# Modulation inside the RWKV projection's stage, and the context's projections without the columns that no state reads

## The chip, the core and the metric

One core of a Trainium2 chip runs the whole program. The metric is the device time of one execution, in microseconds (us). TensorE is called PE, VectorE DVE, ScalarE ACT, GpSimd POOL; SP is the engine that only issues transfers. An instruction of the DMA kind is issued by SP or POOL and carried out by 16 DMA engines.

## The reference

One layer of a transformer-like block over 2048 latent tokens and 256 context tokens, D = 1024, in float32. What matters here is its beginning:

```python
mod = silu(c) @ w_mod + b_mod          # 6 vectors of D: sh1 sc1 g1 sh2 sc2 g2
modc = silu(c_ctx) @ w_mod + b_mod     # the same for the context
h = layer_norm(x) * (1 + sc1) + sh1
hc = layer_norm(ctx) * (1 + csc1) + csh1
p, pc = h @ w_in, hc @ w_in            # columns: HGRN q i zf zb g (512 each), then RWKV r k v (512 each) and low-rank parts
```

From p and pc two recurrences run, HGRN2 and RWKV-7, in both directions. The latent scans start from the state that the context's scans end in; of the context nothing else is used, since with one layer no output is wanted for it. A state is fed by k, v and the decays. The query q and gate g of HGRN, and r and the gate's low-rank columns of RWKV, only form outputs. After the scans come a readout (with g1), a mixture of experts (with sc2, sh2, g2) and the last layer norm.

## The kernel before

The program is a row of seven stages with a barrier between them: `modulation`, `rw_projection`, `hg_projection_and_prep`, `scans`, `readout`, `experts`, `combine`. In a stage each engine runs its own list of instructions and waits on semaphores; the order in each list is the order of the code.

**modulation** (lines 124 to 228). SP loads c, c_ctx and the HGRN lower-bound logits `lbl` (4-byte elements scattered over partitions), then all of w_mod, 24 MB, in three parts b of 8 transfers of 1 MB, then the bias rows (L160), zeros for the borders of the scratch tensors `rw_lat` and `rw_ctx` (L164 to L167) and 8448 rows of 12 bytes for `row_list` (L170). PE multiplies each part as its eight transfers have landed (L226): 32 matmuls with the two silu columns as weights. DVE adds the bias (L216), and SP stores the 12288 sums for both inputs to `s_mod` in DRAM (L173).

**rw_projection**. SP first reads scale and shift back as columns (L549); PE, ACT and DVE wait for them through `cols_ready`. Then come 9 groups of 256 tokens, group 0 the context. For each group DVE normalises x (L645 to L655, with a power on POOL, L577), PE turns it into 16 tiles (L707), ACT and DVE apply scale and shift while they copy the tiles to `hT` (L616, L665), and PE forms 14 outputs of 128 x 256 from `hT` and the RWKV weights `w_rw`, 8 matmuls each (L721). Two PSUM banks take turns: DVE copies the even outputs (L675), ACT the odd ones (L625). PE's list is turn(0), turn(1), products(0), turn(2), products(1), and so on. Before output o PE waits until the bank's engine has copied output o - 2:

```python
freed, each = (s["dve_freed"], s["act_freed"])[o % 2], 7
wait(pe, freed, each * g + o // 2)
```

POOL stores `hT` (L582) and the 14 outputs (L591). SP loads the HGRN weights `w_hg`, 10 MB, for the next stage (L566).

**hg_projection_and_prep**. Group by group PE forms the HGRN outputs from `hT`: q (4 outputs of 128 x 256, L874), z (8, the decays of both directions), i and g (2 each, 128 x 512, L871). Between them stand the small matmuls of the RWKV preparation (L1089 to L1120), two halves of 128 tokens a group, whose shifted inputs DVE builds first (`shift`, L1136 to L1153, 14 tiles at once) from what SP loads out of `rw_ctx` or `rw_lat` (L956). The streams are merged by a written time for each step; four PSUM banks hold HGRN outputs until DVE has read them.

Each float32 matmul instruction leaves two records in the trace.

## Time and profile before

| | us |
|---|---|
| time, median of 3 runs | 4923.35 (4911.92 to 4924.96) |
| the profiled execution, its own time | 4895.91 |
| its span, first to last instruction | 4894.1 |
| modulation, until rw_projection's first instruction | 94.87 |
| rw_projection, until the next stage's first instruction | 635.78 |
| PE busy in the span | 4312.2 (88%) |

The profiled execution took 4895.91 us, 1.8 us more than its span and 27.4 us less than the median of the runs. A timeline row gives the start and the duration of an instruction or of several merged ones, and in brackets how long its engine had been idle and whose signal ended that. "Busy" PE time counts matmuls. The DMA share is the mean busy share of 16 engines and can pass 1 where transfers overlap in an engine.

### The profile page before, as it was taken

What the parts mean: (1) busy time and instruction counts of PE and PEld (TensorE: products, weight loads), DVE (VectorE), ACT (ScalarE), POOL (GpSimd) and SP (SyncE); (2) the same over time, 40 slices, a digit from 0 to 9 for tenths busy, and PEclk for the clock granted to TensorE, in tenths of its full rate; (3) what the DMA queues carried; (4) which work ended last, traced back from release to release, by engine and by line L of the source; (5) the groups of instructions that cost most, each with busy time, mean ns of one, the idle gap of its engine ahead of it and who ended that gap; (6) DMA issues with size and microseconds to landing.
All of it is one profiled execution on the core that took longest, in us unless ns stands there. A gap on an engine that the chain in (4) does not pass through costs nothing. (4 is left out here: it accounts for less than half of the span.)

```text
span 4894.1 us, 124383 instructions
## 1 busy us (share of the span) xinstructions
PE 4312.2 (88%) x47746; PEld 2948.8 (60%) x47746; DVE 2182.8 (45%) x4021; ACT 1217.1 (25%) x3134; POOL 1545.0 (32%) x1931
## 2 busy tenths in 40 slices
PE   2999979999978989888988895877699999998997
PEld 0777856667658888888888884444333333333333
DVE  1111156767756555555555554888311111111115
ACT  0000034444434343433333332332000000000000
POOL 0000001110116565665656563443422222221220
PEclk7999989999989999999999997988799999999999
DMA  9411155665642322222232324442675899999877
GB/s 291 175 64 55 46 155 187 202 209 184 205 160 78 98 77 85 83 75 88 76 98 77 98 76 145 143 139 95 252 309 223 356 389 395 388 395 417 330 287 292
DMA packets 321434, 917.01 MB, mean 187 GB/s; under 512 B 72528, under 2 KB 171216, under 8 KB 271600
## 3 DMA queue, kind: packets, MB, share of 16 engines
...
## 5 line engine op out<-in xcount | busy, mean ns | idle before, releaser
L2490 PE MATMUL exp_gate_up<-exp_w_gate,exp_rows_and_rowsT 128*64 128x512 f32 x1664 | 739.9, 602 | 43.9 <-DMA exp_w_up<-in_moe_w_up_dram 42.9
L2490 PE MATMUL exp_gate_up<-exp_w_up,exp_rows_and_rowsT 128*64 128x512 f32 x1664 | 740.6, 602 | 0.0
L2490 PEld LDWEIGHTS exp_gate_up<-exp_w_gate,exp_rows_and_rowsT 128*64 128x64 f32 x1664 | 229.0, 139 | 528.1 <-issue 527.9
L1554 POOL TENSOR_TENSOR rw_A_level<-rw_A_rho_beta,const_level_masks 128x256 f32<-128x256 f32 x432 | 370.6, 877 | 459.8 <-DVE rw_A_rho_beta L1570 335.7
L721 PE MATMUL rwp_product<-rwp_hT,rwp_w_rw 128*128 128x256 f32 (+1 forms) x2016 | 443.5, 383 | 0.0
L721 PEld LDWEIGHTS rwp_product<-rwp_hT,rwp_w_rw 128*128 128x128 f32 (+1 forms) x2016 | 380.8, 189 | 60.9
L874 PE MATMUL hgp_product<-hgp_hT,const_w_hg 128*128 128x256 f32 x1728 | 393.7, 383 | 15.8 <-DMA hgp_hT<-s_hT 15.8
L2441 DVE TENSOR_TENSOR exp_hidden<-exp_hidden,exp_gate_up 64x512 f32<-64x512 f32 x104 | 71.9, 692 | 741.6 <-ACT exp_hidden L2422 741.6
L2515 PE MATMUL exp_down<-exp_w_down,exp_hiddenT 128*64 128x512 f32 x1664 | 380.0, 598 | 1.3
L874 PEld LDWEIGHTS hgp_product<-hgp_hT,const_w_hg 128*128 128x128 f32 x1728 | 326.6, 192 | 70.4 <-DMA hgp_hT<-s_hT 16.2
L1585 DVE TENSOR_TENSOR rw_inverse<-rw_inverse,rw_inverse_bank 128x512 f32<-128x512 f32 x288 | 196.9, 684 | 308.1 <-PE rw_inverse_bank L1464 307.4
L2422 ACT ACTIVATE exp_hidden<-exp_gate_up 64x512 f32<-64x512 f32 x104 | 61.2, 588 | 966.3 <-PE exp_gate_up L2490 966.3
L2399 POOL DMA_INDIRECT s_yb<-exp_out,exp_row_slot x104 | 103.5, 996 | 622.3 <-PE exp_rows_turned L2475 496.2
L1461 PE MATMUL rw_inverse_bank<-rw_inverse,rw_X 64*64 64x64 f32 x5760 | 240.1, 221 | 43.9 <-issue 25.9
L871 PE MATMUL hgp_product<-const_w_hg,hgp_hT 128*128 128x512 f32 x576 | 253.9, 596 | 2.0 <-DVEq L859 2.0
L2044 PE MATMUL read_projected<-read_w_out,read_mixT 128*128 128x512 f32 x512 | 237.9, 625 | 4.0 <-DVE read_w_out L1909 2.3
L1514 ACT ACTIVATE rw_X<-rw_inverse_bank 128x256 f32<-128x256 f32 x360 | 135.2, 380 | 419.4 <-PE rw_inverse_bank L1453 413.5
L1461 PEld LDWEIGHTS rw_inverse_bank<-rw_inverse,rw_X 64*64 64x64 f32 x5760 | 201.8, 135 | 61.3 <-issue 51.9
L1453 PE MATMUL rw_inverse_bank<-rw_inverse,rw_A_level 64*64 64x64 f32 x5760 | 217.3, 222 | 22.9 <-issue 11.2
L406 POOL TENSOR_TENSOR hg_scaled_qk<-hg_qkf,hg_exponent 128x256 f32<-128x256 f32 x252 | 194.6, 772 | 128.5 <-PE hg_score_psum L424 72.1
L2515 PEld LDWEIGHTS exp_down<-exp_w_down,exp_hiddenT 128*64 128x64 f32 x1664 | 121.1, 136 | 184.9 <-issue 178.7
L2490 PEld LDWEIGHTS exp_gate_up<-exp_w_up,exp_rows_and_rowsT 128*64 128x64 f32 x1664 | 229.3, 139 | 0.0
...
## 6 DMA issues: line engine op xcount, KB each, us to landing
exp_w_gate<-in_moe_w_gate_dram SPq DMA_DIRECT2D x208, 1024.0 KB
exp_w_up<-in_moe_w_up_dram SPq DMA_DIRECT2D x208, 1024.0 KB
exp_w_down<-in_moe_w_down_dram SPq DMA_DIRECT2D x104, 2048.0 KB
...
```

Source lines behind the costliest of these rows:

```text
L406: nc.gpsimd.tensor_tensor(zk, level_views(k, d, l)[1], dk, ALU.mult)
L721: mm = nc.tensor.matmul(mp[o % 2][0:width, 0:GROUP], w_in[:, k, c0 - 5 * D_HG:c0 - 5 * D_HG + width], hT[b][:, k, :], start=(k == 0), stop ...
L871: mm = nc.tensor.matmul(self.mp[o % 4][:], self.hT[b][:, k, j * P:(j + 1) * P], self.w[:, k, c0:c0 + D_HG], start=(k == 0), stop=(k == KD ...
L874: mm = nc.tensor.matmul(self.mp[o % 4][:, 0:GROUP], self.w[:, k, c0:c0 + P], self.hT[b][:, k, :], start=(k == 0), stop=(k == KD - 1))
L1453: i = nc.tensor.matmul(self.pa[d][q, 0, j, :], self.al[d][l % 2][q, j, :], self.rt[u][d][q, 1, j, :], start=True, stop=True)
L1461: i = nc.tensor.matmul(self.pa[d][q, 0, j, :], self.x[d][q, j, :], self.rt[u][d][q, 0, j, :], start=True, stop=True)
L1514: nc.scalar.activation(self.x[d][:], self.pa[d][:, 0], ACT.Copy).then_inc(s["x_ready"], 1)
L1554: nc.gpsimd.tensor_tensor(self.al[d][l % 2][:], self.ar[u][d][:, :, 0, :], self.K["lvc"][:, d, l, :].unsqueeze(1).broadcast_to([P, NPAIR, ...
L1585: V.tensor_tensor(rt[:], rt[:], self.pa[d][:], ALU.add).then_inc(s["r_ready"], 1)
L2044: mm = self.nc.tensor.matmul(self.py[j][:], self.mT[:, k, :], self.w_out[:, k, j * 512:(j + 1) * 512], start=(k == 0), stop=(k == KD - 1))
L2490: i = nc.tensor.matmul(pgu[u][q:q + BLK], xT[:, k, r * BLK:(r + 1) * BLK], w[r][:, k, :], start=(k == 0), stop=(k == KD - 1))
L2515: i = nc.tensor.matmul(pd[u][c * 64 + x:c * 64 + x + BLK], hT[u][:, k, x:x + BLK], wd[r][:, k, c * 512:(c + 1) * 512], start=(k == 0), sto ...
```

## The change

The stage `modulation` is gone; a class `Modulation` adds its steps to the lists of `rw_projection`. Its weights go, one part of 8 MB at a time, into the memory of `w_hg`, which the HGRN weights fill later. Part 0 (sh1 and sc1 for both inputs) is multiplied after turn(0), turned into columns on PE, and given to `cols` without DRAM; parts 1 and 2 are multiplied after products(0) and products(1), their sums stored by POOL ahead of group 7. Each part's load waits until the part before it is multiplied, and `w_hg`'s load until the third is. In group 0 the r outputs (o < 4) and the gate's low-rank output (o = 13) are not computed, stored or loaded; nor are q and g of HGRN, for which DVE writes zeros. Context loads of the preparation bring 8 and 1 tiles where it was 12 and 2; the others are set to zero once.

```diff
-def modulation(nc, A, S, K):
...
+class Modulation:
...
+        self.w = area[:].rearrange("p k c -> p (k c)")[:, 0:KD * 2 * D].rearrange("p (k c) -> p k c", k=KD)
...
+    def load_w(self, sp, b):
+        if b > 0:
+            sp.wait_ge(self.s["part_done"], b)
+        for k in range(KD):
+            sp.dma_start(self.w[:, k, :], self.A["w_mod"][0, k * P:(k + 1) * P, b * 2 * D:(b + 1) * 2 * D]).then_inc(self.got[k // 2], 16)
+
+    def load_rest(self, sp):
+        A, S, s = self.A, self.S, self.s
+        for r in range(2):
+            sp.dma_start(self.bias[:, r].rearrange("p j k -> p (j k)"), A["b_mod"][0, 0:2 * D].rearrange("(c p) -> p c", p=P)).then_inc(s["bias_loaded"], 16)
+        for d in range(2):
+            for l in range(2):
+                sp.dma_start(self.lbl[:, d, l, :], A["hg_lb_logits"][d, l].rearrange("(h p) -> p h", p=P)).then_inc(s["lb_loaded"], 16)
...
+    def store(self, pool):
+        s = self.s
+        pool.wait_ge(s["rows_added"], 8)
+        for j in range(4):
+            pool.dma_start(self.places(self.S["mod"])[j][:, 1:3], self.row[32 * j:32 * j + 2]).then_inc(s["rows_stored"], 16)
...
+    def dve_start(self, dve):
+        nc, s, K = self.nc, self.s, self.K
+        o = Order(dve, s["mod_order"])
+        dve.wait_ge(s["sigmoid_done"], 1)
+        nc.vector.tensor_tensor(self.cs[:].rearrange("p k r -> p r k"), self.cols[:], self.sg[:], ALU.mult).then_inc(s["silu_done"], 1)
+        dve.wait_ge(s["lb_loaded"], 64)
...
+    def dve_rows(self, dve, b):
+        nc, s = self.nc, self.s
+        if b == 1:
+            dve.wait_ge(s["row_bias_loaded"], 16 * 8)
+        dve.wait_ge(s["part_done"], b + 1)
+        for j in range(4):
...
+    def pe(self, pe, b):
...
+        for k in range(KD):
+            if k % 2 == 0:
+                pe.wait_ge(self.got[k // 2], 32 * (b + 1))
+            for j in range(4):
+                mm = nc.tensor.matmul(self.acc[32 * j:32 * j + 2, :], self.cs[:, k, :], self.w[:, k, j * 512:(j + 1) * 512],
+                                      start=(k == 0), stop=(k == KD - 1))
+        mm.then_inc(s["part_done"], 1)
...
+        dead = lambda g, o: isinstance(g, int) and g == 0 and (o < 4 or o == NO - 1)
...
+                mod.load_w(sp, 1)
+                mod.pads(sp)
+                mod.load_w(sp, 2)
+                load_x(3, 1)
+                load_x(4, 0)
+                sp.wait_ge(mod.s["part_done"], 3)
                 for k in range(KD):
                     sp.dma_start(K["w_hg"][:, k, :], A["w_in"][0, k * P:(k + 1) * P, 0:5 * D_HG]).then_inc(s["hg_w_loaded"], 16)
...
-                    for lo, hi, rows in ((0, 12, P), (12, 14, GATE_LORA)):
+                    for lo, hi, rows in ((4, 12, P), (12, 13, GATE_LORA)) if ctx_group else ((0, 12, P), (12, 14, GATE_LORA)):
...
+                mod.store(pool)
                 stores(NG - 2, 1)
...
+                    if isinstance(g, int) and g == 0:
+                        mod.dve_copy(dve)
+                        mod.dve_columns(dve, cols, s["cols_ready"])
+                        dve.wait_ge(s["cols_ready"], 1)
                     turn(g, b, half, row)
...
+                mod.dve_start(dve)
                 ahead(0, 0, 0, 0)
                 ahead(1, 1, 0, 1)
                 outputs(0, 0, 0)
+                mod.dve_rows(dve, 1)
                 ahead(2, 0, 1, 1)
                 outputs(1, 1, 0)
+                mod.dve_rows(dve, 2)
...
+                        if dead(g, o):
+                            if o < NO - 1:
+                                pe.sem_inc(s["product_done"], 1)
+                            continue
...
-                pe.wait_ge(s["cols_ready"], 1)
+                        mm.then_inc(s["product_done"], 2 if dead(g, o + 1) else 1)
+
+                pe.wait_ge(mod.s["ident_ready"], 1)
                 turn(0, 0)
+                mod.pe(pe, 0)
+                mod.pe_turn(pe)
                 turn(1, 1)
                 products(0, 0)
+                mod.pe(pe, 1)
                 turn(2, 0)
                 products(1, 1)
+                mod.pe(pe, 2)
...
+def unused(g, kind):
+
+    return isinstance(g, int) and g == 0 and kind in "qg"
...
+                if unused(g, kind):
+                    nc.vector.memset(self.qo[:, :, j, :], 0.0).then_inc(s["q_ready"], 1)
...
+            if unused(g, kind):
+                if kind == "q":
+                    pe.sem_inc(s["product_done"], 1)
+                continue
...
-STAGES = [modulation, rw_projection, hg_projection_and_prep, scans, readout, experts, combine]
+STAGES = [rw_projection, hg_projection_and_prep, scans, readout, experts, combine]
```

The transfers that SP queues first. Before, from the logits to the store of the sums (`mod_w` is w_mod, `mod_row` the bias rows):

```order
L154 DMA mod_lb_logits<-in_hg_lb_logits_dram 128x4x1 x4
L157 DMA mod_w<-in_w_mod_dram 128x2048 x24
L160 DMA mod_row<-in_b_mod_dram 1x3x512 x8
L164 DMA s_rw_lat<-mod_zeros 128x14x64
L165 DMA s_rw_lat<-mod_zeros 128x14x64
L166 DMA s_rw_ctx<-mod_zeros 128x14x1
L167 DMA s_rw_ctx<-mod_zeros 128x14x1
L170 DMA s_row_list<-mod_spare_rows 128x66x3
L173 DMA s_mod<-mod_row 6x1x512 x4
```

Now, from the start to the second part of w_mod (`const_w_hg<-in_w_mod_dram` is w_mod in `w_hg`'s memory):

```order
L153 DMA rwp_c_cols<-in_c_dram 128x8x1
L154 DMA rwp_c_cols<-in_c_ctx_dram 128x8x1
L612 DMA rwp_x<-in_ctx_dram 128x1024 x2
L160 DMA const_w_hg<-in_w_mod_dram 128x2048 x8
L165 DMA rwp_mod_bias<-in_b_mod_dram 128x16x1 x2
L168 DMA rwp_lb_logits<-in_hg_lb_logits_dram 128x4x1 x4
L622 DMA rwp_w_rw<-in_w_in_dram 128x768 x8
L612 DMA rwp_x<-in_x_dram 128x1024 x2
L622 DMA rwp_w_rw<-in_w_in_dram 128x960 x8
L612 DMA rwp_x<-in_x_dram 128x1024 x2
L160 DMA const_w_hg<-in_w_mod_dram 128x2048 x8
L174 DMA rwp_mod_row<-in_b_mod_dram 1x2x512 x8
```

The logits stood ahead of the first weights and stand behind the first part of them now, with the bias columns, and ahead of the RWKV weights.

DVE's list at the start, with what each row waits for. Before, up to the first sums:

```order
L201 TENSOR_TENSOR mod_lb_max<-mod_lb_logits 128x8 [waits mod_inputs_loaded]
L202 TENSOR_TENSOR mod_lb_logits<-mod_lb_logits,mod_lb_max 128x2x4 [waits mod_dve_order]
L203 TENSOR_TENSOR mod_lb_logits<-mod_lb_logits,mod_lb_max 128x2x4 [waits mod_dve_order]
L205 TENSOR_TENSOR mod_c_silu<-mod_c_cols,mod_c_sig 128x2x8 [waits mod_sigmoid_done]
L207 TENSOR_TENSOR mod_lb_sum<-mod_lb_exp 128x8 [waits mod_lb_exp_done]
L208 RECIPROCAL mod_lb_sum<-mod_lb_sum 128x8 [waits mod_dve_order]
L209 TENSOR_TENSOR const_lb<-mod_lb_exp,mod_lb_sum 128x8 [waits mod_dve_order]
L210 TENSOR_TENSOR const_one_minus_lb<-mod_lb_exp,mod_lb_sum 128x8
L216 TENSOR_TENSOR mod_row<-mod_acc,mod_row 2x512 [waits mod_k_tile_used,mod_bias_loaded]
```

Now, up to the first normalisation (`rwp_x` is the context's rows):

```order
L224 TENSOR_TENSOR rwp_c_silu<-rwp_c_cols,rwp_c_sig 128x2x8 [waits rwp_sigmoid_done]
L227 TENSOR_TENSOR rwp_lb_max<-rwp_lb_logits 128x8 [waits rwp_lb_loaded]
L228 TENSOR_TENSOR rwp_lb_logits<-rwp_lb_logits,rwp_lb_max 128x2x4 [waits rwp_mod_order]
L229 TENSOR_TENSOR rwp_lb_logits<-rwp_lb_logits,rwp_lb_max 128x2x4 [waits rwp_mod_order]
L231 TENSOR_TENSOR rwp_lb_sum<-rwp_lb_exp 128x8 [waits rwp_lb_exp_done]
L232 RECIPROCAL rwp_lb_sum<-rwp_lb_sum 128x8 [waits rwp_mod_order]
L233 TENSOR_TENSOR const_lb<-rwp_lb_exp,rwp_lb_sum 128x8 [waits rwp_mod_order]
L234 TENSOR_TENSOR const_one_minus_lb<-rwp_lb_exp,rwp_lb_sum 128x8
L719 BN_STATS rwp_stats<-rwp_x 128x6 [waits rwp_x_loaded0]
```

The wait for the logits came first on DVE and stands now between the silu and group 0's normalisation, for which PE's turn(0) waits.

PE's list in group 0 of the HGRN stage. Before, from its first product:

```order
L874 MATMUL hgp_product<-hgp_hT,const_w_hg 128x256 x8
L1089 MATMUL prep_bank<-prep_tanh_w,prep_low_rank_w 128x128 x8
L1089 MATMUL prep_bank<-prep_mixed,prep_low_rank_w 128x128 x4
L1094 MATMUL prep_bank<-prep_gate_w,prep_sig_gate 128x512
L874 MATMUL hgp_product<-hgp_hT,const_w_hg 128x256 x8
L1099 MATMUL prep_bank<-prep_t,prep_head_blocks 128x512
L1103 MATMUL prep_bank<-const_ident,prep_mixed 128x128 x4
L874 MATMUL hgp_product<-hgp_hT,const_w_hg 128x256 x24
L1113 MATMUL prep_bank<-const_ident,prep_decay 128x128 x4
L1113 MATMUL prep_bank<-const_ident,prep_inv_decay 128x128 x4
L874 MATMUL hgp_product<-hgp_hT,const_w_hg 128x256 x8
```

Now, from its first instruction:

```order
L1201 MATMUL prep_bank<-prep_tanh_w,prep_low_rank_w 128x128 x8
L1201 MATMUL prep_bank<-prep_mixed,prep_low_rank_w 128x128 x4
L1206 MATMUL prep_bank<-prep_gate_w,prep_sig_gate 128x512
L1211 MATMUL prep_bank<-prep_t,prep_head_blocks 128x512
L1215 MATMUL prep_bank<-const_ident,prep_mixed 128x128 x4
L983 MATMUL hgp_product<-hgp_hT,const_w_hg 128x256 x8
L1225 MATMUL prep_bank<-const_ident,prep_decay 128x128 x4
L1225 MATMUL prep_bank<-const_ident,prep_inv_decay 128x128 x4
L983 MATMUL hgp_product<-hgp_hT,const_w_hg 128x256 x8
```

The four q outputs that stood at the head, after the low-rank matmuls and ahead of the first z are gone; the first product is z now. At the group's end the row `hgp_product<-const_w_hg,hgp_hT 128x512 x16` (g) is gone too.

## Rows read from the trace of the kernel before

**Rows 1.** The page: the span, TensorE's busy tenths in 40 slices.

```profile
span 4894.1 us, 124383 instructions
PE   2999979999978989888988895877699999998997
```

**Rows 2.** Timeline of the SP queue: start us, duration us, engine, line, operation, count.

```profile
2.07 2.47 SPq L154 DMA_DIRECT2D mod_lb_logits<-in_hg_lb_logits_dram  x4
...
4.59 37.56 SPq L157 DMA_DIRECT2D mod_w<-in_w_mod_dram  x24
42.19 7.72 SPq L160 DMA_DIRECT2D mod_row<-in_b_mod_dram  x8
```

**Rows 3.** Busy time of two stretches: five engines' busy us, granted clock, DMA share, GB/s.

```profile
2.00:6.45 4.45, 0.00 (x0) 0.00 (x0) 0.00 (x0) 0.24 (x1) 0.88 (x6) 1.00 0.69 28
71.00:90.50 19.50, 5.92 (x52) 1.10 (x44) 5.87 (x9) 0.00 (x0) 0.00 (x0) 0.76 1.67 8
```

**Rows 4.** Timeline of 0 to 150 us; in brackets the idle time before, and its releaser.

```profile
6.45 0.17 DVE L201 TENSOR_TENSOR mod_lb_max<-mod_lb_logits 128x8 f32<-128x8 f32 x1 [6.45 <-DMA mod_lb_logits<-in_hg_lb_logits_dram]
...
8.75 0.16 DVE L210 TENSOR_TENSOR const_one_minus_lb<-mod_lb_exp,mod_lb_sum 128x8 f32<-128x8 f32 x1
...
27.36 8.69 PE L226 MATMUL mod_acc<-mod_w,mod_c_silu 128*2 128x512 f32 x64 [27.36 <-DMA mod_w<-in_w_mod_dram]
...
47.14 9.04 PE L226 MATMUL mod_acc<-mod_w,mod_c_silu 128*2 128x512 f32 x64 [11.08 <-DMA mod_w<-in_w_mod_dram]
47.95 0.15 PEld L226 LDWEIGHTS mod_acc<-mod_w,mod_c_silu 128*2 128x2 f32 x4 [0.70 <-issue]
...
51.72 0.10 PEld L226 LDWEIGHTS mod_acc<-mod_w,mod_c_silu 128*2 128x2 f32 x4 [0.33 <-issue]
...
68.54 5.72 DVE L216 TENSOR_TENSOR mod_row<-mod_acc,mod_row 2x512 f32<-2x512 f32 x8 [59.63 <-DMA mod_row<-in_b_mod_dram]
```

**Rows 5.** The same timeline from 102 to 125 us, first group's normalisation to first products.

```profile
102.86 0.69 DVE L645 BATCH_NORM_STATS2 rwp_stats<-rwp_x 128x6 f32<-128x512 f32 x1 [3.34 <-DMA rwp_x<-in_ctx_dram]
...
107.41 3.65 PE L707 MATMUL rwp_turned<-const_ident,rwp_x 128*128 128x128 f32 x16 [30.49 <-DVE rwp_x L655]
...
110.24 2.64 DVE L665 TENSOR_SCALAR rwp_hT<-rwp_turned,rwp_mod_cols 128x128 f32<-128x128 f32 x8 [2.10 <-PE rwp_turned L707]
...
118.65 3.68 PE L707 MATMUL rwp_turned<-const_ident,rwp_x 128*128 128x128 f32 x16 [7.60 <-DVE rwp_x L655]
...
121.52 2.64 DVE L665 TENSOR_SCALAR rwp_hT<-rwp_turned,rwp_mod_cols 128x128 f32<-128x128 f32 x8 [2.03 <-PE rwp_turned L707]
```

**Rows 6.** Timelines of TensorE alone and of VectorE alone, 118 to 310 us.

```profile
122.12 48.89 PE L721 MATMUL rwp_product<-rwp_hT,rwp_w_rw 128*128 128x256 f32 x224
175.61 3.67 PE L707 MATMUL rwp_turned<-const_ident,rwp_x 128*128 128x128 f32 x16 [4.59 <-DVE rwp_x L655]
...
174.74 1.69 DVE L655 TENSOR_SCALAR rwp_x<-rwp_x,rwp_mean_var,rwp_rstd 128x1024 f32<-128x1024 f32 x2 [3.60 <-POOL rwp_rstd L577]
```

**Rows 7.** Timeline of TensorE, start of the HGRN projection and preparation stage.

```profile
658.87 2.42 PE L1089 MATMUL prep_bank<-prep_tanh_w,prep_low_rank_w 32*128 32x128 f32 x13 [12.28 <-ACT prep_tanh_w L1017]
...
664.75 5.73 PE L874 MATMUL hgp_product<-hgp_hT,const_w_hg 128*128 128x256 f32 x16
...
730.24 13.90 PE L871 MATMUL hgp_product<-const_w_hg,hgp_hT 128*128 128x512 f32 x32
...
747.52 1.37 PE L1089 MATMUL prep_bank<-prep_tanh_w,prep_low_rank_w 32*128 32x128 f32 x13
```

**Rows 8.** Timelines of VectorE (first three) and GpSimd (last) in that stage.

```profile
650.12 2.03 DVE L1136 TENSOR_TENSOR prep_mixed<-prep_raw 128x1792 f32<-128x1792 f32 x1 [28.19 <-DMA prep_raw<-s_rw_ctx]
...
672.79 0.42 DVE L835 TENSOR_TENSOR hgp_q_out<-hgp_product,hgp_sig 128x256 f32<-128x256 f32 x1 [7.19 <-ACT hgp_sig L814]
...
735.31 2.02 DVE L1153 TENSOR_TENSOR prep_mixed<-prep_mixed,prep_raw 128x1792 f32<-128x1792 f32 x1 [0.24 <-DVE prep_bonus L1220]
...
690.34 2.21 POOL L779 DMA_DIRECT2D s_hg_in<-hgp_q_out  x4 [51.40 <-DVE hgp_q_out L835]
```

More of the change, by code:

```diff
@@ L539, in rw_projection @@
         w_loaded = [m.sem(f"w_loaded{b}") for b in range(len(blocks))]
+        mod = Modulation(nc, m, S, A, K, K["w_hg"])
         outs = [(5 * D_HG + j * P, P) for j in range(12)] + [(5 * D_HG + 12 * P, GATE_LORA), (5 * D_HG + 12 * P + GATE_LORA, GATE_LORA)]
         NO = len(outs)
+        dead = lambda g, o: isinstance(g, int) and g == 0 and (o < 4 or o == NO - 1)
         with nc.Block() as block:
@@ L546, in _ @@
             def _(sp):
-                for r, (src, c0) in enumerate(((1, 0), (0, 0))):
-                    for j in range(2):
-                        sp.dma_start(cols[:, r, j, :], S["mod"][src, (c0 + j) * D:(c0 + j + 1) * D].rearrange("(k p) -> p k", p=P)).then_inc(s["cols_loaded"], 16)
                 def load_x(g, b):
@@ L564, in _ @@
                 load_x(2, 0)
+                mod.load_w(sp, 1)
[4 more added lines that the diff above has]
+                sp.wait_ge(mod.s["part_done"], 3)
                 for k in range(KD):
                     sp.dma_start(K["w_hg"][:, k, :], A["w_in"][0, k * P:(k + 1) * P, 0:5 * D_HG]).then_inc(s["hg_w_loaded"], 16)
-                with sp.Fori(1, NG // 2) as i:
+                with sp.Fori(2, NG // 2) as i:
                     load_x(2 * i + 1, 1)
@@ L570, in _ @@
                 sp.wait_ge(s["hg_w_loaded"], 16 * KD)
+                sp.wait_ge(mod.s["pads_stored"], 16 * 5)
             @block.gpsimd
@@ L810, in act @@
             p = self.mp[o % 4]
+            if unused(g, kind):
+                if kind == "q":
+                    act.sem_inc(s["sig_ready"], 1)
+                nth += 1
+                continue
             act.wait_ge(s["product_done"], self.NO * g + o + 1)
@@ L816, in act @@
                 nc.scalar.activation(sig[:, nth % 2, 0, :], p[:, 0:GROUP], ACT.Sigmoid, scale=-1.0)
-                nc.scalar.activation(sig[:, nth % 2, 1, :], p[:, 0:GROUP], ACT.Sigmoid).then_inc(s["sig_ready"], 1)
+                nc.scalar.activation(sig[:, nth % 2, 1, :], p[:, 0:GROUP], ACT.Sigmoid).then_inc(s["sig_ready"], 3 if j == 7 and unused(g, "g") else 1)
             else:
@@ L866, in pe @@
                 pe.wait_ge(s[f"hT_loaded{b}"], 8 * (g - b) + 16)
+            if unused(g, kind):
+                if kind == "q":
+                    pe.sem_inc(s["product_done"], 1)
+                continue
             if not (isinstance(g, int) and g == 0) or o >= 4:
@@ L875, in pe @@
                                           start=(k == 0), stop=(k == KD - 1))
-            mm.then_inc(s["product_done"], 1)
+            mm.then_inc(s["product_done"], 3 if (kind, j) == ("z", 7) and unused(g, "g") else 1)
 def by_pair(t):
@@ L950, in load @@
         sp.sem_inc(self.K["turns"], 1)
-        for lo, hi, rows in ((0, 12, P), (12, 14, GATE_LORA)):
-            if isinstance(q, int) and q < 2:
+        ctx = isinstance(q, int) and q < 2
+        for lo, hi, rows in ((4, 12, P), (12, 13, GATE_LORA)) if ctx else ((0, 12, P), (12, 14, GATE_LORA)):
+            if ctx:
                 dst, src = self.raw[0:rows, lo:hi, 0:P + 2], self.S["rw_ctx"][lo:hi, 0:rows, q * P:q * P + P + 2]
@@ L994, in pool_start @@
         o = Order(pool, s["order_pool"])
-        o.link(nc.gpsimd.memset(self.raw[GATE_LORA:, 12:14, :], 0.0))
+        o.link(nc.gpsimd.memset(self.raw[:, 0:4, :], 0.0))
+        o.link(nc.gpsimd.memset(self.raw[:, 13, :], 0.0))
+        o.link(nc.gpsimd.memset(self.raw[GATE_LORA:, 12, :], 0.0))
         o.link(nc.gpsimd.memset(self.mu[GATE_LORA:, 12:14], 0.0))
```

226 lines of the change are left out of this document (124 added, 102 removed).

## The prediction

> **What bounds the kernel now.** I read the page's slices first. TensorE is at 9 or more tenths almost everywhere; the first slice of 122 us is the hole, with 2 tenths [rows 1]. The timeline of that slice tells why: PE's first matmul waits 27.36 us for a third of w_mod and then 11 us for each further third, DVE's first sum waits 59.63 us [rows 4], and products begin at 122.12 [rows 6]. So up to there the limit is the SP queue: 24 MB of weights, then 12,032 writes of 4 and 12 bytes (2 x 1792 for the context's borders, 8448 for `row_list`) that keep the DMA engines busy from 71 to 90.5 us at 8 GB/s [rows 3], while the store of the sums, the load of the columns and the context's rows stand behind them. After that PE is the limit: 48.89 us of products a group, and 4 to 5 us of idle between groups, in which PE waits for DVE, and DVE 3.60 us for POOL's power [rows 6]. In the HGRN stage the context's group is held up at its head by PE, ACT and DVE in turn [rows 7, 8].
>
> **The change part by part.** The sum is made against the profiled execution, 4895.91 us.
>
> *The way to the first products.* Part 0 of w_mod now goes behind the context's rows (1 MB) but ahead of the logits (2.47 us of issue saved [rows 2]). Parts 0 and 1 were in at 27.36 and 47.14 [rows 4], so 8 MB take 19.8 us and 1 MB 2.5 us; the two cancel, and part 0 is in at 27.4. PE's list puts turn(0) ahead of part 0, turn(0) needs DVE's normalisation, and DVE's list now puts the logits ahead of that. They, and the bias columns, are queued behind part 0: 2 x 2048 + 4 x 512 = 6144 elements of 4 bytes. That the queue is served in order the bias rows show: issued at 42.19 [rows 2], they held DVE until 68.5, when all of w_mod was in [rows 4]. For their price, the 4096 such loads (c and logits) kept the engines 0.69 of 4.45 us busy [rows 3], 0.75 ns each, 4.6 us for 6144. Its upper bound is the price of the small writes, 19.5 us for 12,032 [rows 3], 1.6 ns each or 10 us; its lower bound 0. I take the loads' price: 32.0. From here on it is a chain on the path:
> - logits: 2.5 us (6.45 to 8.91 [rows 4]): 34.5;
> - normalisation until the first turn 4.55, turn 3.65 [rows 5]: 42.7;
> - part 0: 16 sets of four weight loads. Cold they follow at 0.85 us, later at 0.43 [rows 4]. Products after a turn run at the fast pace from the start (48.89 us for 224 records [rows 6]), so I take 16 x 0.43 = 6.9; bound 8.7 [rows 4]. 49.6;
> - two copies on DVE and on ACT (5.72/8 = 0.7 us each [rows 4]), four transposes (a quarter of 3.65 us [rows 5]), four column sums of 0.17 us: 3.1 us, 52.7, which takes the place of the trip through DRAM;
> - scale and shift 2.7, normalisation of group 1 4.55: turn(1) at 60.0. DVE is through with it 5.5 us after its start (118.65 to 124.16 [rows 5]).
>
> Before, products(0) did not wait for that last step: they began at 122.12, 2 us ahead of DVE's end [rows 5, 6]. Now the first output computed is o = 4, whose bank counts as free only when DVE has run over o = 0 and 2, and those stand behind hT(1) in its list. So products(0) begin at 65.6, and not 122.1: **56.5 us**. What covers the rest: w_rw (7 MB, 16.5 us) and group 1's rows (2.5) stand behind the small loads and are in at 51; if they weren't, products would wait that long.
>
> *Fewer outputs.* 5 of 14 outputs of group 0 go; w_rw is in, so each is on the path: 48.89 x 5/14 = **17.5 us**. Products(0) end at 97.0.
>
> *Parts 1 and 2.* Their loads are covered: part 1 is asked for at 49.6 and in at 73 (20 us after group 2's rows), wanted at 97; part 2 is asked for at 104, after the small writes have had their 20 us, in at 126, wanted at 164. `w_hg` starts at 171 and is needed some 400 us on. Their PE time isn't covered. Each puts 6.9 us into PE's list, and DVE's four sums (2.9 us) ahead of the next normalisation, which so far was done under the products and now begins after them: 6.9 + 2.9 + 4.55 us to the next turn, for 4.59 before [rows 6]. **-9.8 us** each, -19.6.
>
> *POOL.* Four stores ahead of group 7's hT store. POOL's power is what DVE waits for at each group's end [rows 6], so they show: four issues took 2.21 us [rows 8]. **-2.2.**
>
> Up to the HGRN stage: 56.5 + 17.5 - 19.6 - 2.2 = 52.2 us.
>
> *HGRN, context's group.* Of the four q outputs the first ran in the wait for the first tanh (12.28 us of idle remain [rows 7]) and is worth nothing. The second took 5.73 us between the low-rank matmuls and the transposes, from which ACT and then DVE hung, DVE idle for 7.19 us [rows 7, 8]: 5.7 us on the path. The third and fourth are followed by a transpose that waits for DVE, so I count nothing (bound 7 us). The raw load (1728 packets then 1120, a third less, at the end of DVE's 28.19 us of idle [rows 8]) is worth 0 to 2; I take 1.5. Last g, 13.9 us: behind it the next group's low-rank matmuls came at 747.52 [rows 7], though their input was ready on DVE at 735.31 + 2.02 = 737.33 [rows 8]. With g gone PE waits for DVE there: 737.33 - 5.7 - 1.5 + 0.6 for tanh = 730.7, so **16.8 us** in all, the 5.7 and 1.5 included. Bounds: 5.7 if the later lead is given back in the group that follows, 28.4 if PE's whole list counts (5.7 + 7 + 13.9 + 1.8). Zeros for q and g on DVE stand where multiplications stood, and cost no more.
>
> Sum: 52.2 + 16.8 = 69 us, 4895.9 to **4827**. The runs stand 16 to 29 us above that execution; from the median, 4923.35 - 69 = **4854**. I give the latter, since the time after will be such a median. Nothing from the scans on is touched.
>
> *A rule against the change.* The small loads, on which the start hangs, cost 0.75 ns each by [rows 3]. The Trainium skill's page "DMA: Bandwidth & Descriptors", section "Bandwidth" (Measured), gives about 10.5 ns a packet, and its "Rules for kernel authors" warn of one descriptor per element for strided data. By that figure 6144 packets are an estimated 64 us and the gain 69 - 60 = 9 us. The trace does not agree: 12,032 small writes took 19.5 us [rows 3], a sixth of the page's price.
>
> **The rivals.**
> *The logits come early*, alongside part 0 and not behind it. Then turn(0) is over before the weights are in, part 0 ends 2 us after its last load, at 29.4, and group 1's rows (42) become the limit: turn(1) at 46.5, products at 52. Gain 69 + 13.6 = 83, time 4841. Against it stands the 59.63 us wait of the bias rows [rows 4].
> *PE's whole list counts in HGRN*: 52.2 + 28.4 = 81, time 4843. For it: PE is the bound of that stage from 671 on; against it: DVE's waits at the head [rows 8].
> *The HGRN lead is given back* in the next group, where DVE's chain has the longer list: 52.2 + 5.7 = 58, time 4865.
> *The small loads hold the queue* at fourteen times the price of [rows 3]: 60 us more, time 4914, no measurable change. The page's figure is this case. Both rows of [rows 3] speak against it.
> *Slower.* One mechanism could do it: parts 1 and 2 are now awaited inside the PE-bound stretch. If the small writes between them held the queue, part 2 would come late, PE would stand still at its place behind products(1), and all later groups with it. The writes have 11 us of cover (end 93, part 2 asked for at 104), the part 38 more (126 to 164). It takes 69 us beyond these 49 to be slower: 138 us for writes that took 19.5 [rows 3]. Time then over 4923.
>
> **How the numbers follow.** Forecast 4854, 60%; logits early 8%; PE's list 10%; lead given back 15%; queue held 3%; slower 2%; another loss of over 55 us, 2%. A measurement of this kernel can tell 0.3%, 15 us, from no change. The first four are faster by more: 93%; queue held and the other loss, 5%, within; 2% slower. Range: low end of the gain 69 - 5.4 (small writes' price) - 5.4 (three parts cold) - 11.1 (HGRN) = 47, high 69 + 4.6 + 11.6 = 85, so 4876 to 4838. The runs spread by 13 us, and the profiled execution lies 27 below the median; I widen by 6 and by 18: **4820 to 4882**, which takes in the first four cases.
>
> **What would show it.** The first turn on PE near 39 us, held by DVE, and DVE by the logits' load; part 0 in 6.9 us; products(0) near 66 and 31 us long, PE idle 2 us ahead of them; gaps of about 7 us ahead of turn(2) and turn(3) behind DVE's sums; the next stage 52 us earlier, at 584; the second group's low-rank matmuls 69 us earlier. A turn near 10 us makes the logits' step wrong. A product that waits for w_mod shows the cover wrong, and a second group of HGRN that starts less than 10 us nearer to its stage's start shows the last term wrong.

## The result, and the profile after

The changed kernel took 4886.88 us (median, 4881.96 to 4904.25), the kernel before beside it 4922.48 (4911.92 to 4933.69): a ratio of 0.9932 [0.9916, 0.9949]. It is 35.6 us or 0.7% faster, where 69 us were forecast, and lies 5 us above the range. A second measurement, below, gave 0.994, a gain of 26.6 us. The profiled execution took 4884.89 us, only 11.0 less than that of before. So the question is where half of the gain went, and why the profiles show still less of it.

The page of the kernel after; the last row is the DMA queue that brings code (packets, MB, share), of which the page of before reads 329 packets:

```profile
span 4883.0 us, 124011 instructions
PE   5898789999979888888888885887699999998997
...
q8 instruction: 346, 5.67, 0.5%
```

The timeline of the kernel after, at its start (start us, duration, engine, line; in brackets the idle time before, and its releaser; the first two rows from the timeline of SP):

```profile
7.82 19.51 SPq L165 DMA_DIRECT2D rwp_mod_bias<-in_b_mod_dram  x2
27.37 2.95 SPq L168 DMA_DIRECT2D rwp_lb_logits<-in_hg_lb_logits_dram  x4
...
33.52 0.17 DVE L227 TENSOR_TENSOR rwp_lb_max<-rwp_lb_logits 128x8 f32<-128x8 f32 x1 [29.12 <-DMA rwp_lb_logits<-in_hg_lb_logits_dram]
...
39.51 3.65 PE L788 MATMUL rwp_turned<-const_ident,rwp_x 128*128 128x128 f32 x16 [39.51 <-DVE rwp_x L729]
...
43.08 7.05 PE L277 MATMUL rwp_mod_acc<-const_w_hg,rwp_c_silu 128*2 128x512 f32 x64
...
59.78 3.68 PE L788 MATMUL rwp_turned<-const_ident,rwp_x 128*128 128x128 f32 x16 [7.46 <-DVE rwp_x L729]
...
63.79 31.32 PE L806 MATMUL rwp_product<-rwp_hT,rwp_w_rw 128*128 128x256 f32 x144 [0.33 <-DVEq L749]
...
95.03 7.05 PE L277 MATMUL rwp_mod_acc<-const_w_hg,rwp_c_silu 128*2 128x512 f32 x64
...
102.64 2.84 DVE L263 TENSOR_TENSOR rwp_mod_row<-rwp_mod_acc,rwp_mod_row 2x512 f32<-2x512 f32 x4 [7.08 <-PE rwp_mod_acc L277]
...
109.97 3.67 PE L788 MATMUL rwp_turned<-const_ident,rwp_x 128*128 128x128 f32 x16 [7.89 <-DVE rwp_x L729]
```

This is the forecast's chain, step by step: DVE held by the logits until 33.5 (32.0 forecast), the first turn at 39.5 (39), part 0 in 7.05 us (6.9), turn(1) at 59.8 (60.0), products at 63.8 (65.6) for 31.3 us, and DVE's sums ahead of turn(2), which waits 7.9 us where it waited 4.59 [rows 6]. The later part of the stage and the start of the next, TensorE alone:

```profile
177.20 3.65 PE L788 MATMUL rwp_turned<-const_ident,rwp_x 128*128 128x128 f32 x16 [7.59 <-DVE rwp_x L729]
...
470.00 3.49 PE L788 MATMUL rwp_turned<-const_ident,rwp_x 128*128 128x128 f32 x16 [7.29 <-DVE rwp_x L729]
473.33 96.86 PE L806 MATMUL rwp_product<-rwp_hT,rwp_w_rw 128*128 128x256 f32 x448
603.54 2.42 PE L1201 MATMUL prep_bank<-prep_tanh_w,prep_low_rank_w 32*128 32x128 f32 x13 [33.36 <-ACT prep_tanh_w L1129]
```

The last row answers to 658.87 in [rows 7]: 55.3 us earlier. Up to here the forecast (52.2) holds, POOL's stores included (7.29 us of idle at group 7 for 5.1 to 5.2 at its neighbours). The end of the HGRN stage's context group:

```profile
674.75 2.02 DVE L1265 TENSOR_TENSOR prep_mixed<-prep_mixed,prep_raw 128x1792 f32<-128x1792 f32 x1 [0.24 <-DVE prep_bonus L1332]
...
677.81 5.48 PE L983 MATMUL hgp_product<-hgp_hT,const_w_hg 128*128 128x256 f32 x16 [7.96 <-DVEq L964]
677.85 0.35 DVE L943 TENSOR_SCALAR hgp_k_out<-hgp_sig,const_one_minus_lb 128x256 f32<-128x256 f32 x1 [0.24 <-DVE hgp_f_out L944]
...
683.22 1.37 PE L1201 MATMUL prep_bank<-prep_tanh_w,prep_low_rank_w 32*128 32x128 f32 x13
```

The second group's low-rank matmuls come at 683.22 where they came at 747.52 [rows 7]: 64.3 us. That is 9.0 from the group's first such matmuls on; 16.8 were forecast for the group, 1.5 of them ahead of these matmuls.

From there on the gain shrinks, in stages in which the change alters no instruction. A row for the masks of the RWKV scan marks the scans' start and end ("x72: shortest/median/longest ns, first to last start"). Of the kernel before, with the row of the same stretch that gives busy us by engine (PE, PEld, DVE, ACT, POOL), granted clock, DMA share and GB/s:

```profile
L1570 DVE TENSOR_TENSOR rw_kappas<-rw_inverse_bank,const_before_upto x72: 673/678/693, 1477.3 to 2933.7; 128x512 f32<-128x512 f32 x72
...
1477.00:2932.00 1455.00, 1306.95 (x33492) 1211.92 (x33494) 801.80 (x1411) 553.22 (x1473) 878.99 (x1051) 0.99 0.29 83
```

Of the kernel after:

```profile
L1682 DVE TENSOR_TENSOR rw_kappas<-rw_inverse_bank,const_before_upto x72: 673/681/693, 1419.0 to 2921.0; 128x512 f32<-128x512 f32 x72
...
1419.00:2920.00 1501.00, 1329.97 (x33506) 1232.37 (x33503) 798.95 (x1412) 552.88 (x1473) 872.52 (x1051) 0.98 0.28 81
```

The scans begin 58.3 us earlier and end 12.7 us earlier. They take 46 us more for the same work: TensorE idles 171.0 us instead of 148.1 (the stretch less PE's busy time), and its matmuls take 23 us more at a lower granted clock. What ended that idle time stands in the waits of TensorE (us in total, times, longest). Before:

```profile
PE rw_inverse_bank L1461 <- issue: 25.3, 25, 1.5
PE rw_inverse_bank L1432 <- issue: 18.5, 7, 3.9
...
PE rw_inverse_bank L1453 <- issue: 11.2, 8, 1.8
```

After (the matmuls of L1461 and L1432 are now L1573 and L1544):

```profile
PE rw_inverse_bank L1544 <- issue: 28.3, 9, 4.3
PE rw_inverse_bank L1573 <- issue: 21.5, 12, 3.5
...
PE rw_chain_bank L1513 <- issue: 9.9, 8, 1.5
PE rw_chain_bank L1515 <- issue: 9.4, 9, 1.4
```

"Issue" is time in which the engine waited for nothing that the profile shows. All such rows together are 90.1 us before and 110.5 after, nearly the whole difference in idle time; the lines have changed, and several stop 7 to 9 times, about once in each of the loop's 8 passes. One kind is plain from the kernel: L1432 (now L1544) is the first matmul of the loop, and its 7 stops before are the 7 jumps back to it, 2.1 to 3.9 us each. After, the same 7 make 25.9 of the 28.3 us. The first of them before, and after:

```profile
1794.94 1.35 PE L1432 MATMUL rw_inverse_bank<-rw_operands 64*64 64x128 f32 x14 [3.90 <-issue]
...
1744.60 1.76 PE L1544 MATMUL rw_inverse_bank<-rw_operands 64*64 64x128 f32 x14 [4.34 <-issue]
```

In the same stretch a code packet of 16 KB arrives 18 to 20 times in 100 us. That suggested the theory tested first: the change took 84 matmuls on balance (336 instructions: a float32 matmul is two weight loads and two matmuls) out of TensorE's list ahead of these loops, so the borders between pieces of code fall on other instructions. From the rows, 66,986 records in 1455 us at 19 packets in 100 us make 242 a packet, and with the waits and register instructions (325 of the loop's 8069) an estimate of some 253 instructions in one piece; I count pieces of 256.

### The profile page after: what moved, and what is told of

The parts are those of the page before. It is cut to its first block and busy times, and to the rows that moved or that the text cites. A ratio compares the mean times of both kernels' runs of the same rounds, so it can differ in the third digit from the quotient of the medians.

```text
span 4883.0 us, 124011 instructions
## 1 busy us (share of the span) xinstructions
PE 4278.5 (88%) x47574; PEld 2935.0 (60%) x47574; DVE 2175.0 (45%) x4020; ACT 1214.6 (25%) x3127; POOL 1541.3 (32%) x1938
## 5 line engine op out<-in xcount | busy, mean ns | idle before, releaser
L806 PE MATMUL rwp_product<-rwp_hT,rwp_w_rw 128*128 128x256 f32 (+1 forms) x1936 | 424.8, 382 | 0.3 <-DVEq L749 0.3
L806 PEld LDWEIGHTS rwp_product<-rwp_hT,rwp_w_rw 128*128 128x128 f32 (+1 forms) x1936 | 364.4, 189 | 59.0 <-issue 0.7
L983 PE MATMUL hgp_product<-hgp_hT,const_w_hg 128*128 128x256 f32 x1664 | 380.8, 384 | 13.1 <-DVEq L964 13.1
L983 PEld LDWEIGHTS hgp_product<-hgp_hT,const_w_hg 128*128 128x128 f32 x1664 | 314.7, 192 | 66.1 <-DVEq L964 16.0
L1573 PE MATMUL rw_inverse_bank<-rw_inverse,rw_X 64*64 64x64 f32 x5760 | 237.8, 222 | 52.1 <-ACT rw_X L1626 30.1
L980 PE MATMUL hgp_product<-const_w_hg,hgp_hT 128*128 128x512 f32 x544 | 240.3, 597 | 1.9 <-DVEq L964 1.9
L1573 PEld LDWEIGHTS rw_inverse_bank<-rw_inverse,rw_X 64*64 64x64 f32 x5760 | 199.8, 135 | 69.2 <-issue 59.7
L1565 PE MATMUL rw_inverse_bank<-rw_inverse,rw_A_level 64*64 64x64 f32 x5760 | 216.0, 221 | 13.9 <-DVE rw_inverse L1697 5.4
```

What stands on the lines that cost most here:

```text
L806: mm = nc.tensor.matmul(mp[o % 2][0:width, 0:GROUP], w_in[:, k, c0 - 5 * D_HG:c0 - 5 * D_HG + width], hT[b][:, k, :], start=(k == 0), stop ...
L980: mm = nc.tensor.matmul(self.mp[o % 4][:], self.hT[b][:, k, j * P:(j + 1) * P], self.w[:, k, c0:c0 + D_HG], start=(k == 0), stop=(k == KD ...
L983: mm = nc.tensor.matmul(self.mp[o % 4][:, 0:GROUP], self.w[:, k, c0:c0 + P], self.hT[b][:, k, :], start=(k == 0), stop=(k == KD - 1))
L1565: i = nc.tensor.matmul(self.pa[d][q, 0, j, :], self.al[d][l % 2][q, j, :], self.rt[u][d][q, 1, j, :], start=True, stop=True)
L1573: i = nc.tensor.matmul(self.pa[d][q, 0, j, :], self.x[d][q, j, :], self.rt[u][d][q, 0, j, :], start=True, stop=True)
```

## Experiments on the place of the code

"Place" is the number of the scan loop's first instruction in TensorE's list, modulo 256: 119 before, 39 after. "35 turns" is the time from the 1st to the 71st of the 72 starts above.

**before_again** and **after_again** are the two kernels once more.

> The kernel before, profiled a second time. In the first pair of profiles the gain stands at 58 us when the scans begin and at 11 us when they end: 35 turns of the scans took 1454.8 us before and 1500.7 after, though no instruction of that stage was changed. Three theories. Place of the code: TensorE's list is 336 instructions shorter ahead of the scans' loop, so the borders of the 16 KB pieces in which its code is fetched fall on other instructions; then this kernel's 35 turns take 1455 us again, within 6 us. Chance of an execution: the turns of any kernel vary from 1455 to 1500; then this one is as likely near 1485 as near 1455. The change itself (data or memory): 1455 again. Time against the kernel before: no difference, 0 +- 7 us.

> The changed kernel, profiled a second time. Place of the code: the 35 turns take 1500 us again, within 6 us, and TensorE stops for no visible reason at the same lines as in the first profile. Chance of an execution: anything from 1455 to 1500. The change itself: 1500 again. Time: 35 us below the kernel before.

**after_pad336** restores the count at the head of TensorE's list:

```diff
+                for _ in range(336):
+                    pe.sem_inc(mod.s["code_pad"], 1)
                 pe.wait_ge(mod.s["ident_ready"], 1)
```

> The changed kernel with 336 semaphore increments at the head of TensorE's list, where it waits 39 us for its first tile, so that every later loop of that list starts at the same instruction number as in the kernel before. Place of the code: the 35 turns take 1455 us, the code fetches in the HGRN stage disappear as in the kernel before, and the time is about 45 us below the changed kernel and 70 to 80 below the kernel before by profiles' stages. Chance of an execution: no systematic difference from the changed kernel. The change itself: 1500 us, time as the changed kernel.

**before_pad176** has the same loop with 176 in the kernel before, ahead of its wait for the silu.

> The kernel before with 176 semaphore increments at the head of TensorE's list (it waits there 27 us for weights), so that every later loop starts at the same place modulo 256 instructions (16 KB of 64 bytes) as in the changed kernel. Place of the code: the 35 turns take 1500 us, code fetches appear in the HGRN stage, and the time is 40 to 50 us above the kernel before by the profiles. Chance of an execution, and the change itself: 1455 to 1485 us, the time that of the kernel before.

The marks of the scans in the two padded kernels, before_pad176:

```profile
L1573 DVE TENSOR_TENSOR rw_kappas<-rw_inverse_bank,const_before_upto x72: 673/679/693, 1473.5 to 2965.7; 128x512 f32<-128x512 f32 x72
```

and after_pad336:

```profile
L1684 DVE TENSOR_TENSOR rw_kappas<-rw_inverse_bank,const_before_upto x72: 673/678/693, 1428.8 to 2899.9; 128x512 f32<-128x512 f32 x72
```

The scans follow the place and not the kernel: with after's place the kernel before takes 1490.5 us and is 0.6% slower for 176 increments in a wait; with before's place the changed kernel takes 1469.7. TensorE's idle time separates the two groups cleanly (148, 151, 151 us at the old place; 171, 172, 170 at the new), the length less so: the second profile of before took 1469.4, 14.6 more than the first. So the first was a quick one, and the first pair of profiles understates the gain for that reason. The second pair shows only 11.5 us too (4900.17 and 4888.65), there because the changed kernel's profile is the slowest of its six runs. The matmuls' own time follows the place less clearly: 1307 and 1319 us in the two profiles of before and 1318 in after_pad336, 1321 in before_pad176, 1330 and 1334 in the two of after. I had expected 1455, too sharp. In time, before_pad176 lost 26 us where 40 to 50 were expected, and after_pad336 lies 17 us below after_again where 45 were. Two more things missed: the increments took 52.8 us and not less than 39, so products began at 77.7 and 14 us of the padded kernel's gain were lost; and code packets did not appear in before_pad176's HGRN stage.

**after_mm84** pads by 84 matmuls, which took 18.2 us:

```diff
                 pe.wait_ge(mod.s["ident_ready"], 1)
+                for _ in range(84):
+                    nc.tensor.matmul(mod.turned[0:64, 0, 0:64], K["ident"][0:64, 0:64], K["ident"][0:64, 0:64], start=True, stop=True)
                 turn(0, 0)
```

> The changed kernel with 84 small matmuls (64 x 64, on the identity, into a bank that is written again later) at the head of TensorE's list: as many instructions as the change took out of that list, in some 15 us where the 336 increments took 53 and delayed the first products by 14. Place of the code: products(0) at 64 us as in the changed kernel, no code fetches in the middle of the HGRN stage, 35 turns of the scans in 1470 us as in the two runs with that place (1469 and 1470), the profile near 4847 us, 50 to 60 us (1.1 to 1.2%) below the kernel before. If something else in the padded run had made its scans short: 1503 us of scans, as the changed kernel's 4880.

Products began at 63.9 us, the 35 turns took 1477.0, and the time is 59.4 us below the kernel before: 24 to 33 us that the changed kernel (26.6 and 35.6 below) lost by its place.

**mod_only** and **cols_only** make one part of the change each (in the first, `dead` and `unused` return False and the context's ranges are the old ones; in the second the stage `modulation` stays).

> The modulation alone is merged; the context's unused columns are computed as before. TensorE's list is then 12 instructions longer than before ahead of the loops, nearly the old place. By the prediction's terms: 56.5 - 19.6 - 2.2 = 34.7 us at the end of the RWKV stage's products (624 to 589), nothing in the HGRN stage. Place of the code: 1455 to 1475 us for the 35 turns, so these 35 us stay and the time is 0.7% below the kernel before, as much as the whole change gave. Chance of an execution: the same gain with any length of the scans.

> The unused columns alone are dropped; the stage modulation is as before. TensorE's list is 348 instructions shorter than before ahead of the HGRN and scan loops, 12 off the changed kernel's place. By the prediction's terms: 17.5 us at the end of the RWKV stage's products, 9 (measured in the changed kernel's profile) to 16.8 in the HGRN stage. Place of the code: 1490 to 1506 us for the 35 turns, 25 to 40 more than before, so that a kernel that only leaves work out is no faster: -5 to +12 us. If the place does not matter: 1455 to 1475 and 26 to 34 us faster.

mod_only: products end at 584.2 (624.9 before, 589 expected), 1465.3 us of scans, 33 us faster. cols_only: products end at 605.9, 16 to 19 us earlier, but the HGRN stage takes 11.6 us more from its first low-rank matmuls to the scans, with code packets in its middle, and the scans 1487.7. It leaves out work that was on the path and gains nothing, 0.9996 [0.9985, 1.0008].

| kernel | us (before beside it) | ratio | place | 35 turns | PE idle in them |
|---|---|---|---|---|---|
| before, two profiles | | | 119 | 1454.8, 1469.4 | 148, 151 |
| after, two profiles | 4879.05 (4905.65) | 0.994 [0.9922, 0.9957] | 39 | 1500.7, 1506.1 | 171, 172 |
| before_pad176 | 4931.77 (4905.65) | 1.0058 [1.004, 1.0077] | 39 | 1490.5 | 170 |
| after_pad336 | 4861.72 (4905.65) | 0.9912 [0.9896, 0.9928] | 119 | 1469.7 | 151 |
| after_mm84 | 4848.9 (4908.34) | 0.9875 [0.9855, 0.9895] | 118 | 1477.0 | 160 |
| mod_only | 4875.39 (4908.34) | 0.9937 [0.992, 0.9955] | 131 | 1465.3 | 149 |
| cols_only | 4906.75 (4908.34) | 0.9996 [0.9985, 1.0008] | 27 | 1487.7 | 164 |
| best84 | 4828.0 (4908.34) | 0.9829 [0.9811, 0.9847] | 118 | 1482.5 | 160 |
| best20 | 4818.85 (4910.01) | 0.981 [0.9797, 0.9824] | 118 | 1472.2 | 158 |
| best36 | 4823.27 (4910.01) | 0.9827 [0.9812, 0.9841] | 182 | 1474.3 | 156 |
| best52 | 4844.5 (4910.01) | 0.9867 [0.9852, 0.9883] | 246 | 1495.0 | 154 |
| best68 | 4840.8 (4910.01) | 0.9856 [0.9841, 0.9871] | 54 | 1499.3 | 166 |
| only_q | 4827.83 (4919.51) | 0.9819 [0.9802, 0.9836] | 118 | 1475.3 | 163 |
| only_g | 4835.93 (4919.51) | 0.982 [0.9798, 0.9841] | 114 | 1486.9 | 160 |

## A faster version, with five pads

**best84** is after_mm84 with two steps of the start changed: the small loads go ahead of w_mod, and DVE normalises the next group before it adds the sums, under the part's matmuls.

```diff
-                mod.load_w(sp, 0)
                 mod.load_rest(sp)
+                mod.load_w(sp, 0)
...
                 outputs(0, 0, 0)
-                mod.dve_rows(dve, 1)
                 ahead(2, 0, 1, 1)
+                mod.dve_rows(dve, 1)
                 outputs(1, 1, 0)
+                ahead(3, 1, 1, 1)
                 mod.dve_rows(dve, 2)
-                with dve.Fori(1, NG // 2) as i:
+                outputs(2, 0, 1)
+                ahead(4, 0, 2, 1)
+                outputs(3, 1, 1)
+                with dve.Fori(2, NG // 2) as i:
```

> The same with two steps of the change put right by its profile. The logits and bias columns are loaded ahead of part 0 of w_mod, so that DVE's normalisation no longer waits for them: turn(0) before 25 us instead of 39.5, products(0) near 52 instead of 64 (by the prediction's rival, 13.6 us). DVE normalises groups 2 and 3 while TensorE multiplies parts 1 and 2, and adds their sums behind it: the gaps of 7.9 and 7.6 us ahead of turn(2) and turn(3) fall below 2 us, 12 us together. TensorE's products of the RWKV stage end near 545 us (changed kernel 569), the profile near 4823. If group 1's rows, behind 7 MB of weights, set the start: products(0) no earlier than 60 and only the 12 us.

TensorE's timeline of best84:

```profile
1.81 18.18 PE L816 MATMUL rwp_mod_turned<-const_ident 64*64 64x64 f32 x168 [1.81 <-POOL const_ident L189]
19.92 3.64 PE L792 MATMUL rwp_turned<-const_ident,rwp_x 128*128 128x128 f32 x16
...
35.16 3.59 PE L277 MATMUL rwp_mod_acc<-const_w_hg,rwp_c_silu 128*2 128x512 f32 x16 [2.56 <-DMA const_w_hg<-in_w_mod_dram]
...
53.99 31.38 PE L810 MATMUL rwp_product<-rwp_hT,rwp_w_rw 128*128 128x256 f32 x144 [0.33 <-DVEq L749]
85.30 7.05 PE L277 MATMUL rwp_mod_acc<-const_w_hg,rwp_c_silu 128*2 128x512 f32 x64
92.28 1.97 PE L792 MATMUL rwp_turned<-const_ident,rwp_x 128*128 128x128 f32 x16
```

Products begin 10 us earlier, now behind part 0's loads, and the gap ahead of turn(2) is gone. The stage's products end at 540.2, 30.4 us before after_mm84's; 21 us of it are in the measured time, and the profile took 4837.7 us where about 4823 were expected. Late in its scans the same timeline shows stops without a visible reason (the DVE row is from the timeline of all engines):

```profile
2870.79 0.33 PE L1500 MATMUL rw_chain_bank<-rw_tokens,rw_kappas 64*64 64x64 f32 x4 [1.18 <-issue]
...
2874.89 0.68 DVE L1688 TENSOR_TENSOR rw_kappas<-rw_inverse_bank,const_before_upto 128x512 f32<-128x512 f32 x1
...
2875.67 0.68 PE L1559 MATMUL rw_inverse_bank<-const_ident,rw_inverse 64*64 64x64 f32 x16 [0.51 <-issue]
...
2881.20 0.68 PE L1582 MATMUL rw_inverse_bank<-rw_X,rw_inverse 64*64 64x64 f32 x16 [0.82 <-issue]
...
2886.32 0.27 PE L1519 MATMUL rw_chain_bank<-rw_state,rw_operands 64*64 64x64 f32 x3 [1.00 <-issue]
...
2896.00 0.27 PE L1533 MATMUL rw_chain_bank<-rw_tokens 64*64 64x64 f32 x1 [1.13 <-issue]
```

Found again in TensorE's list, the stops other than that of 2875.67 are at instructions 20801, 21312, 21568 and 22081: 511, 256 and 513 apart, within the few that a missing record costs. The distance is that of borders of pieces. The stop at 2875.67 is another kind: instruction 21013, behind a semaphore wait in the list, 0.10 us after DVE's mask ended; so "issue" holds some waits as well. The Trainium skill's page "Runtime: NRT & Kernel Launch", section "Instruction fetch mechanics", says that code comes in blocks of 16 KiB or 256 instructions, which the packets of q8 and this distance bear out, and that crossing a border is mostly hidden. Here it isn't: the four took 0.82 to 1.18 us each. All rows of "issue" together are 86 to 116 us of the scans, from kernel to kernel, and not all of that is borders. Found again in the list in the same way, the 90 us of the first profile of before are some 59 at matmuls with no wait of their own, as these four, 18.5 at the jump back and 13 behind a semaphore wait; the 110 of after are 79, 26 and 5.

Four shorter pads, in the same version:

> The version with the early logits and the hidden normalisations, with 20 small matmuls at the head of TensorE's list where best84 has 84. That is 256 instructions less, so the scans' loop stands at the same place within a piece of 256 instructions. If the place within a piece decides: 35 turns of the scans in 1465 to 1485 us (best84 1482.5), time as best84 within 8 us. If the whole distance from the list's start decides: 1490 to 1506. The HGRN stage had code fetches in its middle when its loop stood at instruction 3505 or 3517 and none at 3852 or later; here it stands at 3596, so either may come, worth up to 10 us.

> The same with 36 small matmuls: the scans' loop 64 instructions further within a piece (182 of 256; 118 in best84, 39 in the changed kernel). No place so far tried lies there. Place of the code: a scans' length of its own between 1440 and 1510, and, as with the other places, an idle time of TensorE in the turns that goes with it (148 to 161 us at 118 to 131; 164 to 172 at 27 to 39). If only an execution's chance decides: the same 1465 to 1485 as best84.

> The same with 52 small matmuls: 246 of 256. As for the one before; nearer to the end of a piece, no number of its own.

> The same with 68 small matmuls: 54 of 256, 15 instructions from the changed kernel's 39. Place of the code: 1485 to 1506 us for the 35 turns, TensorE idle 164 to 172 us in them, and a time 10 to 25 us above best84's. If only an execution's chance decides, or the distance from the list's start: as best84.

best20 has best84's place 256 instructions nearer the start of the list, and its scans are not longer (1472.2 for 1482.5). That fits the place within a piece, and not the whole distance from the start, which had 1490 to 1506. It is the fastest kernel here, 91 us or 1.9% below the kernel before. best68, at 54, is slow as forecast: 22 us above best20, their intervals apart, and 13 above best84. best36 at 182 can't be told from best84, so it separates nothing. best52 is slow, but with only 154 us of idle: its share is in the matmuls (granted clock 0.97 over the scans, 0.99 in best20). So idle time alone doesn't give the length.

## The HGRN term

With q dropped alone (`kind in "q"`), and with g dropped alone (`kind in "g"`), at the place of best20 (only_g four instructions off it):

> best20 with the context's g computed as before, and 16 small matmuls less, so that the loops stand at the same place. From the first low-rank matmuls of the HGRN stage to ACT's decays of the second group it is 87.8 us in the kernel before and 78.8 in every kernel that drops q and g. By the trace's reading, q alone is worth 5.8 us there (82.0), g 3.3. By the prediction's terms, q and the raw load 7.2 (80.6).

> best20 with the context's q computed as before and g dropped. By the prediction's step (TensorE waits only for DVE's last shift at the next group's low-rank matmuls), g alone is worth 9.6 us of the 87.8: 78.2. By the trace of the changed kernel the next group's first q product stands ahead of those matmuls in TensorE's list, and waits there for a bank that DVE reads only behind the last shift: TensorE idle 5 to 8 us ahead of that product, the product itself 5.5 us at half clock where it took 3.6, and g worth 3 to 4 us: 84 to 85.

Measured from ACT's decays of the first group to those of the second (660.95 to 748.72 in the kernel before): 82.6 and 84.4, the latter against 78.2 by the prediction's step. q is worth 5.2 us, g 3.4, both 9.0 (78.8). TensorE in only_g, at the next group's first q product:

```profile
651.94 6.31 PE L989 MATMUL hgp_product<-hgp_hT,const_w_hg 128*128 128x256 f32 x16 [7.97 <-DVEq L970]
```

In only_q, which computes g, that wait is missing:

```profile
650.22 3.62 PE L989 MATMUL hgp_product<-hgp_hT,const_w_hg 128*128 128x256 f32 x16
```

In their times the two (0.9819 and 0.982) are not told apart from best20.

## Why the prediction was wrong, step by step

| term | forecast | measured (first pair of profiles) |
|---|---|---|
| way to the first products | 56.5 | 122.12 - 63.79 = 58.3 |
| five outputs of group 0 | 17.5 | 48.89 - 31.32 = 17.6 |
| parts 1 and 2 | -19.6 | -(7.05 + 7.89 - 4.59) - (7.05 + 7.59 - 4.59) = -20.4 |
| POOL's four stores | -2.2 | -2.2 (7.29 for 5.1) |
| HGRN, context's group | 16.8 | 9.6 (122.6 to 113.0 from the products' end) |
| HGRN, later groups | 0 | -6.0 (64.3 to 58.3) |
| scans | 0 | -45.6 (58.3 to 12.7) |
| readout to the end | 0 | -1.6 (12.7 to 11.1) |

The first four terms make 53.3 us. The stage's products end 54.7 us earlier (624.9 to 570.2); the 1.4 us between are not traced.

- **The start was right**, term by term. The small loads, its riskiest price, landed at 33.5, some 6.1 us behind part 0 if that was in at the forecast's 27.4, between the forecast's price and its upper bound. That is not the elements' price alone: SP's issue of the bias columns had taken 19.51 us, so the last of the small loads was issued only at 30.3, a wait that the forecast did not have. By the figure of the Trainium skill's page "DMA: Bandwidth & Descriptors", section "Bandwidth", which the prediction weighed, an estimate of 91 us; the trace rules that out. The one wait mis-sized was that of output 4's bank, 0.33 us for 2.
- **The HGRN term failed at g.** The step said that with g gone TensorE waits only for DVE's last shift, at the next group's low-rank matmuls. It left out the product ahead of them in TensorE's own list, the next group's first q, which stands in [rows 7] as the gap between 730.24 + 13.90 and 747.52. That product needs the bank of the seventh z, which DVE reads behind the last shift; the 13.9 us of g had covered that. TensorE now idles 7.96 us and the product takes 5.48 us instead of some 3.6, with a granted clock of 0.63 over 677 to 683 us, a mean between half and full. q's share came as sized, 5.2 for 5.7. The raw load's 1.5 stands ahead of the first low-rank matmuls: they came 33.4 us behind the products' end for 34.0 before, so 0.6 (32.0 and 2.0 in cols_only). The rival "lead given back" came near the size, 58 us in all, by luck: it put the loss into the next group, and in after_mm84 the later groups gave back only 1.4 us (63.9 to 62.5).
- **"Nothing from the scans on is touched" failed.** It is true of the work, not of its place in TensorE's list. It cost 24 to 33 us in the measured times (after_mm84's 59.4 less the changed kernel's 35.6 and 26.6), and more in the first pair of profiles, where the kernel before had drawn the quicker of its two scans. No rival held this; "another loss of over 55 us" had the size for that pair alone.
- The two errors make up the difference: 69 less 7.2 for HGRN is about 62, and after_mm84, one instruction from the old place, measured 59.4.
- **The other rivals.** "Logits early" is best84: turn(0) over before the weights, products at 54.0 for a forecast 52. "PE's whole list" fell with g. "Queue held" and "slower" did not come: no product waits for w_mod in the changed kernel.

What stays open: which borders and jumps cost how much, and why the matmuls took longer at a lower granted clock in some of these scans (half of the first pair's loss). Four places gave 1465 to 1482 us (118, 119, 131, 182; one profile of before 1455), five 1487 to 1506 (27, 39, 54, 246, and only_g's 114, but four instructions from a quick one). The profiles of one place lie up to 16 us apart, more than the edges of the two groups, and only_q is quick with 163 us of idle. The runs show that the place moves the scans, not a rule to compute their length from it. The HGRN loop was fetched again on each pass in the changed kernel, cols_only and best52, and not in the others (its stage was 4 to 8 us longer in after than in after_mm84); its place within a piece doesn't explain that, since after and before_pad176 share it.

## What to carry to other kernels

Before a forecast says that a stage is untouched, count what an edit takes out of the same engine's list ahead of it: where a long loop keeps an engine busy and its code streams in by pieces, the place of that code can be worth as much as a removed wait (24 to 33 us here), and a few pads of some dozens of harmless instructions in an idle spot of the start can be tried to move it. When work that covered a wait is dropped, follow the engine's own list from that spot, instruction by instruction, to the next one that needs something: it is that one's wait that comes out, not the wait of the step one has in mind.

## What the runs showed beside this

- A float32 matmul of 64 x 64 with nothing to wait for took 0.22 us at the start (84 in 18.18), a semaphore increment on TensorE 0.16 us (336 until 52.8).
- SP's issue of two small-element loads took 19.51 us in the changed kernel, behind the 8 MB that it had queued just before; the same loads ahead of the weights had the logits in at 13.3 us.
- One kernel's scans differ by 15 us from profile to profile (1454.8 and 1469.4), where its times within one measurement spread by 10 to 26 us; a single pair of profiles can be half wrong on a gain of 30 us.
